# State-space outputs and taps moved between wide products, gate products four quarters apart, in a hybrid decoder layer on eight cores

## The chip, the cores and the metric

The kernel runs on all 8 cores of one Trainium2 chip, the same program on every core with its own slice of the work and without traffic between cores. The metric is the device time of the slowest core in microseconds. Engines: PE is TensorE, DVE is VectorE, ACT is ScalarE, POOL is GpSimd, SP is SyncE, whose queue issues most of the DMAs.

## The reference, cut to what matters

One decoder layer is applied to a prompt of 1024 tokens and to 8 groups of 4 new tokens. The parts that the change touches are the S5 branch (32 groups of 16 channels, 64 complex states each) and the gates of the RG-LRU branch:

```
proj = rms_norm(x) @ w_in          # columns: lru x | s5 u | q | k | v | 3 gates
# A: RG-LRU
r   = sigmoid(xc @ wr + br);  i = sigmoid(xc @ wi + bi)      # 12 blocks of 64x64
a   = exp(-8 softplus(-lam) r);  b = sqrt(1 - a^2) * i * xc
h_t = a_t h_{t-1} + b_t
# B: S5
s_t = A s_{t-1} + B u_t            # complex, diagonal
y_t = Re(C s_t) + D u_t;  z = gelu(y)
# C: dilated window attention;  then gated merge, w_out, MLP
```

## The kernel before

**The tape.** Each core computes for all 1028 tokens the 22 column tiles of `w_in` that need the whole sequence (4 of u, 6 of lru x, 12 of k and v). A tile is 8 steps over the depth; a step is 9 wide matmuls: three products of high and low parts (`w_hi xg_hi`, `w_hi xg_lo`, `w_lo xg_hi`), each on three pieces of 344 or 340 columns. `tape(n, part)` issues a quarter of a tile, 2 steps or 18 wide matmuls (L1637). Tile n writes PSUM banks 0 to 2 or 3 to 5 by its parity; weights have two slots as well. DVE then scales a finished tile into `stage` (L1276, L1278) and makes the low part of the weights of the next tile (`w_lo`, L1102), in `tape_turn`; ACT makes the high part (L752).

**What sets the order.** A list PROG is written out by ticks, a tick being a quarter of a tile (tick 4n + part). Every engine walks the same PROG and emits its own share of each item, so the place of an item in the list is its place in each engine's queue, and SP's DMAs belong to it too. Items of one tick follow that tick's quarter.

**The state-space work** goes in six chunks c (`S5_JS`: 3, 3, 3, 3, 2 and 2 pairs of groups), one per tile from tile 7 on, all in PSUM banks 6 and 7:
- `turn` (PE transposes, L1669; ACT copies to `wtt`, L885),
- `taps` (PE L1682 and L1686; ACT copies to `kpad`, L892; SP then issues 8 DMAs from `kpad` to `toep`, L613),
- `states` (PE L1700, reads `wtt` and `uch`; DVE scans, L1350 is the point where it has read PSUM, `s5_v_read`),
- `out` (PE L1715 with `toep` and L1719 with `rx`; ACT applies gelu, L897; once PE is done with chunk c, SP issues the 8 DMAs of `u_load(c + 2)` into `uch`, L558, which `states(c + 2)` waits for).

Turn, taps, states and out of chunk c stood at ticks 31, 32, 34 and 39, plus 4c.

**The LRU work** goes in six tiles m: `conv` (DVE), `gate_r` and `gate_i` (PE L1732, L1733, into the three banks that the running tape tile doesn't use; ACT tanh, L797 to L800), `gated` (DVE L1378, L1380), `root` (ACT L918, L919), `scan` (DVE, with the scan itself at L1393). `gate_r` stood at ticks 64, 69, 74, 79, 84 and 89, the last one behind the tape, which ends with tick 87. Then come the core's own products: six q and two gate tiles as whole fp32 products (L1766), and from the ninth on split ones (L1790, L1795), whose weights SP loads in a ring of four.

Of the kernel before, what the change touches and what calls it, by code (L numbers as in the profile page):

```python
# [171 lines left out]
VCOLS = C + 1  # L172
NL = T + CW - 1 + TS
# [16 lines left out]
for _c in range(S5_N):  # L190
    _t = S5_TICK + S5_STEP * _c
    _at(_t - 3, "turn", _c)
    _at(_t - 2, "taps", _c)
    _at(_t, "states", _c)
    _at(_t + S5_STEP + 1, "out", _c)
# [4 lines left out]
LRU_TICK, LRU_STEP = _t + 4, 5  # L200
for _m in range(T_XA):
    _t = LRU_TICK + LRU_STEP * _m
    _at(_t, "gate_r", _m, _t // 4)
    if _m:
        _at(_t, "scan", _m - 1)
    if _m + 1 < T_XA:
        _at(_t, "conv", _m + 1)
    _at(_t + 1, "gate_i", _m, (_t + 1) // 4)
    _at(_t + 3, "gated", _m)
    _at(_t + 3, "root", _m)  # L210
# [68 lines left out]
def hybrid_layer(nc, t):  # L279
    v, s, pe, gp = nc.vector, nc.scalar, nc.tensor, nc.gpsimd  # L280
    with ExitStack() as ctx:
# [250 lines left out]
        def _(sy):  # L532
# [63 lines left out]
            for item in PROG:  # L596
# [10 lines left out]
                elif name == "taps":  # L607
                    sy.wait_ge(s5_kpad, n + 1)
                    wait(sy, s5_out, n - 1)
                    for tau in range(L):  # L610
                        off = (L - 1 - tau) * GC
                        nj = S5_JS[n][1]
                        sy.dma_start(toep[tau * GC:(tau + 1) * GC, n % 2, 0:2 * nj], kpad[:, 0:2 * nj, off:off + P]).then_inc(toep_in[n % 2], 16)  # L613
                elif name == "out" and n + 2 < S5_N:
                    u_load(n + 2)
                elif name == "own" and LAST_TILE[n] < I_GLU:
                    weights_due(LAST_TILE[n])
                elif name == "pv":
# [122 lines left out]
        def _(act):  # L741
# [129 lines left out]
            for item in PROG:  # L871
# [14 lines left out]
                elif name == "taps":  # L886
# [4 lines left out]
                    for j in range(nj):  # L891
                        mm = s.activation(kpad[:, 2 * j:2 * j + 2, 7 * GC:], ps[32 * j:32 * j + GC, 6:8, 0:P], ACT.Copy)  # L892
                    mm.then_inc(s5_kpad, 1)
                elif name == "out":
# [725 lines left out]
        def _(te):  # L1620
# [11 lines left out]
            def tape_k(n, k):  # L1632

                b = n % 2
                for part, (w, x) in enumerate(((w_hi, xg_hi), (w_hi, xg_lo), (w_lo, xg_hi))):
                    for q, piece in enumerate(PIECES):
                        mm = pe.matmul(set_piece(b, q), w[:, b, k], x[:, k, piece], start=(k == 0 and part == 0), stop=(k == KD - 1 and part == 2))  # L1637
                return mm

            def tape(n, part):  # L1640
                if part == 0:
                    parts_made(te, n)
                    for bank in range(3 * (n % 2), 3 * (n % 2) + 3):
                        free(bank)
                for k in (2 * part, 2 * part + 1):
                    if n == 0:
                        te.wait_ge(x_lo, k + 1)
                    mm = tape_k(n, k)
                if part == 3:
                    mm.then_inc(mm_done, 1)  # L1650
# [22 lines left out]
            def taps(c):  # L1673
                j0, nj = S5_JS[c]
                columns = [slice(32 * j, 32 * j + GC) for j in range(nj)]
                te.wait_ge(s5_rx, c + 1)
                for bank in (6, 7):
                    free(bank)
                for part in range(2):
                    for a, rows in enumerate(halves):  # L1680
                        for j, out in enumerate(columns):
                            pe.matmul(ps[out, 6 + a, 0:P], bb[rows, part, j0 + j], rx[rows, c % 3, part, j, 0:L].rearrange("p t c -> p (t c)"),  # L1682
                                      start=(part == 0), stop=False)
                for a in range(2):
                    for j, out in enumerate(columns):
                        mm = pe.matmul(ps[out, 6 + a, 0:GC], ident[0:GC, 0:GC], diag[:, 2 * (j0 + j) + a], start=False, stop=True)  # L1686
                mm.then_inc(s5_taps, 1)
                read_by((6, 7), s5_kpad, c + 1)
# [16 lines left out]
            def outputs(c):  # L1705
# [7 lines left out]
                for j in range(nj):  # L1713
                    for a in range(2):
                        pe.matmul(out[j][a], toep[:, c % 2, 2 * j + a], uch[:, c % 2, 2 * j + a, own_chunks], start=(j == 0), stop=False)  # L1715
                for j in range(nj):
# [4 lines left out]
                mm.then_inc(s5_out, 1)  # L1721
# [195 lines left out]
            def total(bank, made, done, together=1):  # L1917

                free(bank)
                for k in range(KD):  # L1920
# [4 lines left out]
            SIDE_STEPS = {"turn": turn, "taps": taps, "states": states, "out": outputs, "scores": att_scores, "vT": att_values,  # L1925
                          "pT": att_turn, "pv": att_out}
            SAMPLE_STEPS = {"s_new": sample_new, "s_scores": sample_scores, "s_probs": sample_probs, "s_values": sample_values,
                            "s_out": sample_out}
            for item in PROG:
                name, n = item[:2]  # L1930
                if name == "tile":
                    tape(n, item[2])
# [150 lines left out]
```

## Time and profile before

| | us |
|---|---|
| median of 3 runs | 719.54 (717.74 to 725.0) |
| the profiled execution, its own time | 726.73 |
| its span on the slowest core (core 2) | 724.6 |
| spans of the 8 cores | 707.7 to 724.6 |
| PE busy | 633.9 (87% of the span) |
| DVE busy | 495.6 (68%) |
| ACT busy | 298.1 (41%) |

The trace is that of core 2. Times in it count from the start of its span, so the span and the run's own time differ by 2.1 us at the ends. The tape's tiles 8 to 14 with the state-space work lie at about 125 to 262 us, the tiles with the LRU work at 262 to 375, the first own products at 375 to 403.

### The profile page before, as it was taken

To read this page: it belongs to the slowest core of one execution; us is meant where nothing else is said; L and a number is where in the kernel's file an instruction comes from. 1 tells how busy PE (TensorE), PEld (TensorE's weight loads), DVE (VectorE), ACT (ScalarE), POOL (GpSimd) and SP (SyncE) were. 2 spreads that over 40 slices of the span, in tenths; PEclk is the share of its full clock that TensorE was granted. 3 is DMA by queue.
4 is the path that set the end of the run, shared out by engine and by line. 5 is a ranking of instruction groups with operands and counts; after the bars stand their busy time and mean duration, and the time that the engine had idled before them with its cause. 6 is when DMAs were issued, how large, how long until landed. Compare 5 with 4: busy or idle time off the path is not lost.

```text
span 724.6 us, 12153 instructions; the slowest of 8 cores (707.7 to 724.6 us)
## 1 busy us (share of the span) xinstructions
PE 633.9 (87%) x4816; PEld 576.3 (80%) x4816; DVE 495.6 (68%) x1017; ACT 298.1 (41%) x512; POOL 42.4 (6%) x64
## 2 busy tenths in 40 slices
PE   3798899697999998978896697999999879997995
PEld 3698899596989996867886556578999879887995
DVE  2977999899789616677686834234534579998773
ACT  4731001021111203856577443135621576776761
POOL 0000000000000030111103311111000000000000
PEclk9999899897999999998999896968999998886887
DMA  8604355312333363544349814343596879889820
GB/s 238 226 0 95 111 87 163 81 24 81 71 94 90 105 163 123 139 138 139 90 157 294 300 54 142 102 143 135 178 301 186 268 284 321 266 266 302 294 93 30
DMA packets 47351, 115.44 MB, mean 159 GB/s; under 512 B 10896, under 2 KB 20432, under 8 KB 47296
## 3 DMA queue, kind: packets, MB, share of 16 engines
q1 hardware_dynamic: 42816, 98.55, 44.3%
q0 software_dynamic: 4480, 16.12, 7.3%
q8 instruction: 38, 0.62, 0.4%
q14 instruction: 17, 0.14, 0.1%
HBM read 99.72 MB, written 12.84 MB: 155 GB/s over the span
## 4 chain that ended last, share of the span: by engine, by line
PE 48%; DVE 29%; issue 9%; ACT 7%; DMA 5%; SPq 1%; DVEq 0%; POOL 0%; ACTq 0%; POOLq 0%
PE ps L1637 16%; PE ps L1790 7%; PE ps L1766 6%; PE ps L1795 4%; DVE xc L1010 3%; PE ps L1851 2%; DMA x_raw<-in_x 2%; DVE w_lo L1102 2%; DVE xc L1393 2%; PE ps L1874 2%; PE ps L1895 1%; DVE w L1102 1%; DVE sums L1439 1%; DVE ext_lo L1102 1%; PE ps L1847 1%
## 5 line engine op out<-in xcount | busy, mean ns | idle before, releaser
L1637 PE MATMUL ps<-xg_hi,w_hi 128*128 128x344 f32 x528 | 122.0, 341 | 29.6 <-DVE w_lo L1102 19.6
L1637 PEld LDWEIGHTS ps<-xg_hi,w_hi 128*128 128x128 f32 x528 | 92.0, 200 | 33.4 <-DVE w_lo L1102 20.4
L1637 PE MATMUL ps<-xg_lo,w_hi 128*128 128x344 f32 x528 | 118.3, 335 | 0.0
L1637 PE MATMUL ps<-xg_hi,w_lo 128*128 128x344 f32 x528 | 115.7, 329 | 0.0
L1637 PEld LDWEIGHTS ps<-xg_lo,w_hi 128*128 128x128 f32 x528 | 94.7, 201 | 0.0
L1637 PEld LDWEIGHTS ps<-xg_hi,w_lo 128*128 128x128 f32 x528 | 93.1, 198 | 0.0
L752 ACT ACTIVATE w_hi<-w_raw 128x1024 fp32r<-128x1024 f32 x45 | 47.2, 1052 | 75.4 <-PE ps L1637 58.9
L1439 DVE TENSOR_REDUCE sums<-ps 128x132 f32<-128x264 f32 x64 | 27.5, 430 | 35.4 <-PE ps L1795 35.2
L1790 PE MATMUL ps<-h_hl,w_hi 128*128 128x264 f32 x200 | 34.5, 322 | 2.8 <-DVE w L1102 2.8
L1102 DVE TENSOR_TENSOR w<-w_raw,w_hi 128x1024 bf16<-128x1024 f32 x23 | 29.8, 1298 | 10.3 <-ACT w_hi L752 10.3
L1790 PEld LDWEIGHTS ps<-h_hl,w_hi 128*128 128x128 f32 x200 | 29.5, 217 | 4.3 <-issue 4.1
L897 ACT ACTIVATE yg<-ps 128x102 f32<-128x102 f32 (+1 forms) x6 | 1.5, 249 | 74.9 <-PE ps L1719 74.9
L1102 DVE TENSOR_TENSOR w_lo<-w_raw,w_hi 128x1024 fp32r<-128x1024 f32 x22 | 26.8, 1219 | 7.7 <-ACT w_hi L752 7.7
L1790 PE MATMUL ps<-hid_hl,ext_hi 128*128 128x264 f32 x176 | 31.3, 330 | 0.0
L1790 PEld LDWEIGHTS ps<-hid_hl,ext_hi 128*128 128x128 f32 x176 | 27.1, 230 | 0.2
L1102 DVE TENSOR_TENSOR ext_lo<-w_raw,ext_hi 128x1024 bf16<-128x1024 f32 x18 | 21.9, 1222 | 7.6 <-ACT ext_hi L752 7.3
L1102 DVE TENSOR_TENSOR ext_lo<-raw_h,ext_hi 128x1024 bf16<-128x1024 f32 x21 | 25.3, 1220 | 1.5 <-ACT ext_hi L752 1.4
L1790 PE MATMUL ps<-h_hl,ext_hi 128*128 128x264 f32 x144 | 24.2, 318 | 0.0
L752 ACT ACTIVATE ext_hi<-raw_h 128x1024 fp32r<-128x1024 f32 x21 | 21.9, 1051 | 4.9 <-PE ps L1795 3.5
L1010 DVE SCALAR_TENSOR_TENSOR xc<-lx,lru_par,xc 128x1031 f32<-128x1031 f32 x18 | 23.3, 1294 | 0.6
L1276 DVE TENSOR_TENSOR stage<-ps,rstd 128x688 f32<-128x688 f32 x18 | 15.7, 874 | 11.6 <-PE ps L1637 9.1
L664 POOL DMA_DIRECT2D lx<-out_keep x6 | 3.5, 588 | 342.3 <-DVEq L1516 265.3
(335 smaller groups left out, 1225.8 us busy)
## 6 DMA issues: line engine op xcount, KB each, us to landing
w_raw<-in_w SPq DMA_DIRECT2D x86, 512.0 KB, 5.3
raw_h<-in_w SPq DMA_DIRECT2D x35, 512.0 KB, 5.4
out_keep<-stage SPq DMA_DIRECT2D x18, 514.0 KB, 4.6
x_raw<-in_x SPq DMA_DIRECT2D x8, 514.0 KB, 10.9
raw_s<-in_w SPq DMA_DIRECT2D x7, 512.0 KB, 5.8
lx<-out_keep POOLq DMA_DIRECT2D x6, 512.0 KB, 5.2
stage<-out_keep POOLq DMA_DIRECT2D x6, 512.0 KB, 7.1
kv<-out_keep POOLq DMA_DIRECT2D x6, 512.0 KB, 4.8
```

The lines of the kernel that those rows point to most:

```text
L752: s.activation(flat(parts_of(i)[0])[:, 0:cols], raw(i)[:, 0:cols], ACT.Copy).then_inc(w_half, 1)
L1010: step(v.scalar_tensor_tensor(out=out, in0=a, scalar=x, in1=b, op0=op, op1=op2))
L1102: v.tensor_tensor(lo, raw(i)[:, 0:cols], hi.bitcast(F32), ALU.subtract).then_inc(low_weight, 1)
L1276: v.tensor_tensor(row[:, 0:688].rearrange("p (b n) -> p b n", b=2), ps[:, 3 * b:3 * b + 2, 0:344], rstd[:, 0:688].rearrange("p (b n) -> p ...
L1393: step(v.tensor_tensor_scan(out=x[:], data0=a[:], data1=b[:], initial=0.0, op0=ALU.mult, op1=ALU.add))
L1439: v.tensor_reduce(sums[:, e % SUMS], got, AXIS.X, ALU.add).then_inc(own_sum, 1)
L1637: mm = pe.matmul(set_piece(b, q), w[:, b, k], x[:, k, piece], start=(k == 0 and part == 0), stop=(k == KD - 1 and part == 2))
L1766: mm = pe.matmul(ps[:, BANK[e], 0:M], w[:, w0 + k], WHOLE[kind][:, k], start=(k == 0), stop=(k == kts - 1))
L1790: pe.matmul(ps[:, BANK[e], 0:2 * M], w_h[:, w0 + k], hl[:, KD * x + k].rearrange("p a n -> p (a n)"), start=(x == 0 and k == 0), stop=False)
L1795: mm = pe.matmul(ps[:, BANK[e], 0:M], w_l[:, w0 + k], whole[:, KD * x + k], start=False, stop=(x == len(parts) - 1 and k == kts - 1))
L1851: mm = pe.matmul(out[:, cols], vn[0:k, 4 * c + x, rows], pt[0:k, a, P * (2 + c) + RQ * x:P * (2 + c) + RQ * x + RQ], start=False, stop=(c ...
L1874: mm = pe.matmul(ps[0:HQ, bank, cols], sq48[:, h], rhs, start=(h == 0), stop=(h == HP - 1))
```

## The change

Outputs and taps become generators that yield after each small step; `tape` draws one step after each wide matmul of the following quarter, except the first three of its even step (15 places, for 9 output and 6 tap steps). What ACT and SP do for them gets items of its own, `taps_kept` and `out_kept`. Taps use columns of their own in banks 6 and 7. In the table, with c the chunk:

| | tick before | tick now |
|---|---|---|
| turn c | after 31 + 4c | after 33 + 4c |
| taps c on PE | after 32 + 4c | within 32 + 4c |
| taps c on ACT and SP (8 DMAs to `toep`) | 32 + 4c | 32 + 4c |
| states c | after 34 + 4c | after 34 + 4c |
| out c on PE, c < 4 | after 39 + 4c | within 40 + 4c, ahead of taps c + 2 |
| out c on ACT and SP (8 DMAs to `uch`), c < 4 | 39 + 4c | 40 + 4c, behind those of taps c + 2 |
| out 4, out 5 | after 55, after 59 | within 56, within 59 |
| `gate_r` m | 64, 69, 74, 79, 84, 89 | 64, 69, 73, 77, 81, 85 |

```diff
@@ schedule
-    _at(_t - 3, "turn", _c)
-    _at(_t - 2, "taps", _c)
+    if _c >= 2:
+        _at(_t - 3, "out", _c - 2)
+    _at(_t - 3, "taps", _c)
+    _at(_t - 2, "taps_kept", _c)
+    if _c >= 2:
+        _at(_t - 2, "out_kept", _c - 2)
+    _at(_t - 1, "turn", _c)
     _at(_t, "states", _c)
-    _at(_t + S5_STEP + 1, "out", _c)
+_at(_t + 1, "out", S5_N - 2)
+_at(_t + 2, "out_kept", S5_N - 2)
+_at(_t + 4, "out", S5_N - 1)
+_at(_t + 5, "out_kept", S5_N - 1)
...
-LRU_TICK, LRU_STEP = _t + 4, 5
-for _m in range(T_XA):
-    _t = LRU_TICK + LRU_STEP * _m
+GATE_TICKS = [_t + 4 + x for x in (0, 5, 9, 13, 17, 21)]
+for _m, _t in enumerate(GATE_TICKS):
@@ SP
-                elif name == "taps":
+                elif name == "taps_kept":
                     sy.wait_ge(s5_kpad, n + 1)
...
-                elif name == "out" and n + 2 < S5_N:
+                elif name == "out_kept" and n + 2 < S5_N:
                     u_load(n + 2)
@@ PE, tape
+                small = (None for steps in beside for _ in steps)
                 for k in (2 * part, 2 * part + 1):
...
+                    for x, (w, xg) in enumerate(((w_hi, xg_hi), (w_hi, xg_lo), (w_lo, xg_hi))):
+                        for q, piece in enumerate(PIECES):
+                            mm = pe.matmul(set_piece(b, q), w[:, b, k], xg[:, k, piece], start=(k == 0 and x == 0),
+                                           stop=(k == KD - 1 and x == 2))
...
+                            if k % 2 or x:
+                                next(small, None)
+                for _ in small:
+                    pass
@@ PE, taps
-                for bank in (6, 7):
-                    free(bank)
+                if c < 2:
+                    free(6)
+                    free(7)
...
-                            pe.matmul(ps[out, 6 + a, 0:P], bb[rows, part, j0 + j], rx[rows, c % 3, part, j, 0:L].rearrange("p t c -> p (t c)"),
-                                      start=(part == 0), stop=False)
+                            pe.matmul(ps[out, 6 + a, TAPS_AT:TAPS_AT + P], bb[rows, part, j0 + j],
+                                      rx[rows, c % 3, part, j, 0:L].rearrange("p t c -> p (t c)"), start=(part == 0), stop=False)
+                        yield
```

SP's queue around tile 10, before. `uch` is loaded by `u_load(2)`, `toep` filled from `kpad` for chunk 2; `out_keep` is the store of a scaled tile:

```order
L546 DMA out_keep<-stage 128x1028 [waits scaled]
L558 DMA uch<-tmp_u_d 16x6x128 [waits s5_out]
L558 DMA uch<-tmp_u_d 16x6x128 x7
L539 DMA w_raw<-in_w 128x1024 [waits low_weight]
L613 DMA toep<-kpad 16x6x128 [waits s5_out,s5_kpad]
L613 DMA toep<-kpad 16x6x128 x7
L546 DMA out_keep<-stage 128x1028 [waits scaled]
```

The same place now (the lines of the file have moved by 8):

```order
L554 DMA out_keep<-stage 128x1028 [waits scaled]
L547 DMA w_raw<-in_w 128x1024 [waits low_weight]
L621 DMA toep<-kpad 16x6x128 [waits s5_out,s5_kpad]
L621 DMA toep<-kpad 16x6x128 x7
L566 DMA uch<-tmp_u_d 16x6x128 [waits s5_out]
L566 DMA uch<-tmp_u_d 16x6x128 x7
L554 DMA out_keep<-stage 128x1028 [waits scaled]
```

The eight loads of `uch` moved from ahead of the weight load to behind the eight copies to `toep`, and the first of those waits for the end of the taps.

PE at the border of tiles 9 and 10, before (wide matmuls, then output, then turn, each in a block):

```order
L1637 MATMUL ps<-xg_hi,w_lo 128x344 x2
L1637 MATMUL ps<-xg_hi,w_lo 128x340
L1715 MATMUL ps<-uch,toep 128x17 x6
L1719 MATMUL ps<-st,rx 128x17 x12
L1669 MATMUL ps<-ident,wt 128x128 x6
L1637 MATMUL ps<-xg_hi,w_hi 128x344 x2
```

Now, inside the first quarter of tile 10 (L1654 is a wide matmul, L1732 and L1737 are the output's):

```order
L1654 MATMUL ps<-xg_hi,w_hi 128x344 x2
L1654 MATMUL ps<-xg_hi,w_hi 128x340
L1654 MATMUL ps<-xg_lo,w_hi 128x344
L1732 MATMUL ps<-uch,toep 128x17 x2
L1654 MATMUL ps<-xg_lo,w_hi 128x344
L1732 MATMUL ps<-uch,toep 128x17 x2
L1654 MATMUL ps<-xg_lo,w_hi 128x340
L1732 MATMUL ps<-uch,toep 128x17 x2
L1654 MATMUL ps<-xg_hi,w_lo 128x344
L1737 MATMUL ps<-st,rx 128x17 x2
```

The output's 18 small matmuls now stand in nine pairs between wide ones, the taps' 18 follow in six threes, and the turn comes a quarter later. (The profile shows each of these small fp32 matmuls as two.)

PE at the end of the tape, before (L1732 and L1733 are a gate product, L1766 the own products in whole fp32):

```order
L1637 MATMUL ps<-xg_hi,w_lo 128x340
L1766 MATMUL ps<-h_own,w_raw 128x132 x16
L1732 MATMUL ps<-xc_112,lru_w 64x512 x4
L1733 MATMUL ps<-xc_112,lru_w 128x7
L1766 MATMUL ps<-h_own,w_raw 128x132 x8
L1732 MATMUL ps<-xc_112,lru_w 64x512 x4
L1733 MATMUL ps<-xc_112,lru_w 128x7
L1766 MATMUL ps<-h_own,w_raw 128x132 x40
```

Now (L1752 and L1753 are a gate product, L1786 the own ones):

```order
L1752 MATMUL ps<-xc_112,lru_w 64x512 x4
L1753 MATMUL ps<-xc_112,lru_w 128x7
L1654 MATMUL ps<-xg_hi,w_hi 128x344 x2
L1654 MATMUL ps<-xg_hi,w_hi 128x340
L1654 MATMUL ps<-xg_lo,w_hi 128x344 x2
L1654 MATMUL ps<-xg_lo,w_hi 128x340
L1654 MATMUL ps<-xg_hi,w_lo 128x344 x2
L1654 MATMUL ps<-xg_hi,w_lo 128x340
L1654 MATMUL ps<-xg_hi,w_hi 128x344 x2
L1654 MATMUL ps<-xg_hi,w_hi 128x340
L1654 MATMUL ps<-xg_lo,w_hi 128x344 x2
L1654 MATMUL ps<-xg_lo,w_hi 128x340
```

Both gate products of the last LRU tile moved from between the first own products into the last tape tile, whose fourth quarter ends the tape behind them.

## Rows read from the trace of the kernel before

**Rows 1.** Windows of core 2 by stage: PE, PEld, DVE, ACT, POOL busy, clock, DMA share
```profile
124.85:262.28 137.43, 124.24 (x1049) 117.49 (x1048) 110.15 (x243) 22.43 (x38) 0.00 (x0) 0.91 0.31 81
...
375.05:402.81 27.76, 19.30 (x150) 17.05 (x149) 17.91 (x26) 20.79 (x39) 7.25 (x12) 0.94 0.88 261
```

**Rows 2.** Chain that ended last, state-space stage: start, us, what
```profile
167.66 2.67 PE ps L1715 x12
...
190.66 1.48 PE ps L1715 x12
192.15 1.47 PE ps L1719 x24
...
194.04 0.85 PE ps L1669 x6
194.89 4.35 PE ps L1637 x18
200.02 5.86 PE ps L1637 x36
```

**Rows 3.** Timeline of PE, state-space stage: start, us, line, count [idle before]
```profile
141.32 2.85 PE L1700 MATMUL ps<-uch,wtt 128*64 128x129 f32 x24 [6.24 <-issue]
...
179.13 0.64 PE L1682 MATMUL ps<-rx,bb 64*16 64x128 f32 x24
179.70 0.27 PE L1686 MATMUL ps<-diag,ident 16*16 16x16 f32 x12
185.76 1.54 PE L1700 MATMUL ps<-uch,wtt 128*64 128x129 f32 x24
...
243.12 1.10 PE L1700 MATMUL ps<-uch,wtt 128*64 128x129 f32 x16
```

**Rows 4.** Timeline of ACT, copies to `kpad` of chunk 2
```profile
180.03 1.15 ACT L892 ACTIVATE kpad<-ps 16x256 f32<-16x256 f32 x3 [3.26 <-PE ps L1686]
```

**Rows 5.** Timeline of SP's queue, chunk 2: start, us until the last is issued
```profile
173.05 3.62 SPq L558 DMA_DIRECT2D uch<-tmp_u_d  x8
...
181.21 5.10 SPq L613 DMA_DIRECT2D toep<-kpad  x8
```

**Rows 6.** The tile `uch`, its DMAs from issue to landing, all 48
```profile
DMA to landing us min/median/max: 1.8/2.3/5.5
```

**Rows 7.** Timeline of DVE, its first read of each chunk's states
```profile
164.42 0.56 DVE L1038 TENSOR_TENSOR t<-ph,ps 128x384 f32<-128x384 f32 x1
...
187.42 0.56 DVE L1038 TENSOR_TENSOR t<-ph,ps 128x384 f32<-128x384 f32 x1 [2.90 <-PE ps L1700]
```

**Rows 8.** Chain that ended last, LRU stage: ACT's root and DVE's scans (L1393)
```profile
318.18 1.07 ACT lb L919
...
322.27 2.32 DVE xc L1393
...
341.50 2.32 DVE xc L1393
...
397.28 2.32 DVE xc L1393
```

**Rows 9.** Timeline of PE, LRU stage and first own products
```profile
323.17 1.09 PE L1732 MATMUL ps<-xc,lru_w 64*64 64x512 f32 x8 [3.24 <-ACT la L800]
...
327.23 1.20 PE L1637 MATMUL ps<-xg_hi,w_hi 128*128 128x344 f32 x3 [2.65 <-ACT lx L800]
...
375.05 3.76 PE L1766 MATMUL ps<-h_own,w_raw 128*128 128x132 f32 x32
...
396.63 3.59 PE L1766 MATMUL ps<-h_own,w_raw 128*128 128x132 f32 x16 [4.62 <-DMA w_raw<-in_w]
402.81 1.76 PE L1790 MATMUL ps<-h_hl,w_hi 128*128 128x264 f32 x8 [2.59 <-DVE w L1102]
```

**Rows 10.** Timeline of SP's queue at the end of the tape
```profile
376.92 0.34 SPq L546 DMA_DIRECT2D out_keep<-stage  x1
377.30 25.72 SPq L539 DMA_DIRECT2D w_raw<-in_w  x10
```

More of the change, by code:

```diff
@@ L172 @@
 VCOLS = C + 1
+TAPS_AT = 512 - P
 NL = T + CW - 1 + TS
@@ L885, in _ @@
                     s.activation(wtt[:, :, 0:nj].rearrange("p a j m -> p a (j m)"), ps[:, 6:8, 0:nj * P], ACT.Copy).then_inc(s5_wtt, 1)
-                elif name == "taps":
+                elif name == "taps_kept":
                     j0, nj = S5_JS[n]
@@ L891, in _ @@
                     for j in range(nj):
-                        mm = s.activation(kpad[:, 2 * j:2 * j + 2, 7 * GC:], ps[32 * j:32 * j + GC, 6:8, 0:P], ACT.Copy)
+                        mm = s.activation(kpad[:, 2 * j:2 * j + 2, 7 * GC:], ps[32 * j:32 * j + GC, 6:8, TAPS_AT:TAPS_AT + P], ACT.Copy)
                     mm.then_inc(s5_kpad, 1)
-                elif name == "out":
+                elif name == "out_kept":
                     j0, nj = S5_JS[n]
@@ L1630, in read_by, with tape @@
                     reader[bank] = (sem, value)
-            def tape_k(n, k):
+            def tape(n, part, beside):
                 b = n % 2
[L1635 to L1640, printed above, removed]
                 if part == 0:
                     parts_made(te, n)
-                    for bank in range(3 * (n % 2), 3 * (n % 2) + 3):
+                    for bank in range(3 * b, 3 * b + 3):
                         free(bank)
+                small = (None for steps in beside for _ in steps)
                 for k in (2 * part, 2 * part + 1):
@@ L1647, in tape @@
                         te.wait_ge(x_lo, k + 1)
-                    mm = tape_k(n, k)
-                if part == 3:
-                    mm.then_inc(mm_done, 1)
+                    for x, (w, xg) in enumerate(((w_hi, xg_hi), (w_hi, xg_lo), (w_lo, xg_hi))):
+                        for q, piece in enumerate(PIECES):
+                            mm = pe.matmul(set_piece(b, q), w[:, b, k], xg[:, k, piece], start=(k == 0 and x == 0),
+                                           stop=(k == KD - 1 and x == 2))
+                            if part == 3 and k == KD - 1 and x == 2 and q == 2:
+                                mm.then_inc(mm_done, 1)
+                            if k % 2 or x:
+                                next(small, None)
+                for _ in small:
+                    pass
                 if n == 1 and part == 1:
@@ L1681, in taps @@
                         for j, out in enumerate(columns):
-                            pe.matmul(ps[out, 6 + a, 0:P], bb[rows, part, j0 + j], rx[rows, c % 3, part, j, 0:L].rearrange("p t c -> p (t c)"),
-                                      start=(part == 0), stop=False)
+                            pe.matmul(ps[out, 6 + a, TAPS_AT:TAPS_AT + P], bb[rows, part, j0 + j],
+                                      rx[rows, c % 3, part, j, 0:L].rearrange("p t c -> p (t c)"), start=(part == 0), stop=False)
+                        yield
                 for a in range(2):
                     for j, out in enumerate(columns):
-                        mm = pe.matmul(ps[out, 6 + a, 0:GC], ident[0:GC, 0:GC], diag[:, 2 * (j0 + j) + a], start=False, stop=True)
-                mm.then_inc(s5_taps, 1)
-                read_by((6, 7), s5_kpad, c + 1)
+                        mm = pe.matmul(ps[out, 6 + a, TAPS_AT:TAPS_AT + GC], ident[0:GC, 0:GC], diag[:, 2 * (j0 + j) + a], start=False, stop=True)
+                    if a:
+                        mm.then_inc(s5_taps, 1)
+                    yield
+                if c < 2:
+                    read_by((6, 7), s5_kpad, c + 1)
             def states(c):
@@ L1715, in outputs @@
                         pe.matmul(out[j][a], toep[:, c % 2, 2 * j + a], uch[:, c % 2, 2 * j + a, own_chunks], start=(j == 0), stop=False)
+                    yield
                 for j in range(nj):
@@ L1720, in outputs @@
                                            st[rows, c % 2, part, j, VCOLS - OC:VCOLS], start=False, stop=(part == 1 and j == nj - 1))
-                mm.then_inc(s5_out, 1)
+                        if j == nj - 1 and part == 1:
+                            mm.then_inc(s5_out, 1)
+                        yield
                 read_by((6, 7), s5_y, c + 1)
@@ L1923, in total @@
                 mm.then_inc(done, 1)
-            SIDE_STEPS = {"turn": turn, "taps": taps, "states": states, "out": outputs, "scores": att_scores, "vT": att_values,
+            SIDE_STEPS = {"turn": turn, "states": states, "scores": att_scores, "vT": att_values,
                           "pT": att_turn, "pv": att_out}
@@ L1928, in _ @@
                             "s_out": sample_out}
+            beside = []
             for item in PROG:
@@ L1931, in _ @@
                 if name == "tile":
-                    tape(n, item[2])
+                    tape(n, item[2], beside)
+                    beside = []
+                elif name == "out":
+                    beside.append(outputs(n))
+                elif name == "taps":
+                    beside.append(taps(n))
                 elif name in ("gate_r", "gate_i"):
```

## The prediction, made before the changed kernel ran

> **What bounds the kernel now.** I read the windows by stage first, then the chain of waits, then the timelines of PE, DVE and SP around one chunk. In the state-space stage PE is busy 124.24 of 137.43 us and DVE 110.15, at a granted clock of 0.91 [rows 1]: the two numbers to compare there are the first and the third. Both engines are nearly full, and the chain changes between them. One chunk on PE is: states 1.54 us, a quarter of 2.8 to 2.9 (36 wide matmuls take 5.86 with the tail of the last), output 1.48 + 1.47, turn 0.85, a quarter that takes 4.35 for 18 wide matmuls where 2.9 would do, taps 0.86 and two quarters 5.86 [rows 2, 3]. The 4.35 us quarter is TensorE at half its clock: 1.2 in place of 2.4 GHz, behind 4 us of small matmuls. DVE's first reads of two chunks lie 23.0 us apart, 2.9 of them its wait for PE, so its own work is some 20.1 us [rows 7]. In the LRU stage the scans come 19.2 us apart [rows 8]: DVE and ACT pass one tile back and forth, and PE waits for both [rows 9].
>
> **Chunks 0 and 1.** PE waits 6.24 us ahead of states 0 for DVE's tables [rows 3]; that stays. DVE's read of chunk 1 at 164.42 [rows 7] stays too. Output 0 must wait until DVE has read chunk 1's states out of banks 6 and 7; it started at 167.66 [rows 2] and can't start earlier, but it now stands 4 wide matmuls into tile 10, so PE has done those by then. From 167.7: 14 wide matmuls 2.2 us, output 2.9, taps 0.86 (0.64 and 0.27, overlapping [rows 3]), and 2.1 for the half clock after the wait, gives an end of the taps at 175.8. Before it was 179.97 [rows 3]. Gain 4.2 us.
>
> **The loads of `uch`, the term that decides.** SP's order is now: eight copies `kpad` to `toep`, then eight loads of `uch`, in tick 40 for chunk 2. The copies need `kpad`, so the taps. From the end of the taps, 179.97, before: ACT's copies end at 181.18 [rows 4], 1.2 us later; the eight copies take 5.10 us to issue [rows 5] (5.14 with the gap behind them); the eighth `uch` load starts 3.2 us after the first, as eight take 3.62 [rows 5]; and it lands 2.3 us after its issue [rows 6]. Sum: 1.2 + 5.14 + 3.2 + 2.3 = 11.85 us. States can't start before. PE's own way there is a quarter, the turn (0.85 less what it overlaps with the next quarter) and a quarter: 2.8 + 0.6 + 2.8 = 6.2 us. So PE waits 5.6 us ahead of states 2 and 3. For the chunks of two pairs the ACT copies are two instead of three, some 0.4 us less, and I estimate 0.3 less for the landing of smaller loads: 11.1 against 6.0, a wait of 5.1 us ahead of states 4 and 5. Before, the loads were issued right behind the output, 12.7 us ahead of states 2 (173.05 [rows 5] to 185.76 [rows 3]), and nobody waited. The four waits sum to 21.4 us. Behind the waiting states stand on PE all further wide matmuls, and on DVE the chunk's scans and the next tables, so there is no cover: the loop states, quarter, output and taps, copies, loads, states is serial.
>
> **The rule against this.** The copies' issue of 5.10 us and their place ahead of the loads are the whole loss, and the transfer itself is 2.3 us [rows 5, 6]. The Trainium skill (DMA: Bandwidth & Descriptors, Issuing engines are not separate DMA queues) says that the time a sequencer takes to start DMAs is usually small beside the DMA itself. By that the wait would nearly vanish. The rows show the opposite for these small ones, so I take the rows; the case in which the loads come in time is a rival below.
>
> **What comes behind such a wait.** After 6.24 us of waiting states 0 took 2.85 us where states 2 took 1.54 [rows 3], and a cold quarter is 4.35 for 2.9 [rows 2]. I count 1.3 + 1.4 = 2.7 us behind each wait (2.3 for a two-pair chunk, whose states took 1.10 warm [rows 3]). What goes away: the cold quarters behind two of the turns (1.4 each), as the waits now put them elsewhere, and the turn's wait for gelu, the 0.4 us between 193.6 and 194.04 [rows 2], four times.
>
> **Small matmuls between wide ones.** Standing alone, output 1 costs 2.95 us [rows 2]. Between wide matmuls, either some of it hides, at most the first weight load of nine steps, or the switches to part of the array cost (taps start 0.1 us later behind a wide matmul than the next wide one would): from -0.9 to +1.1 us per chunk. I take 0, as the block's own row is the nearest, and keep both ends, four times. The Trainium skill (TensorE: Matmul & The Clock Gate, Step-by-step: what each phase is for) says that weight loads are pulled ahead of running matmuls; by it the lower end would hold, some 4 us less in all, which changes the size and not the sign.
>
> **The state-space sum.** The four waiting states start at (before in brackets, the first and the last of them in [rows 3]): chunk 2, 175.8 + 11.85 = 187.7 (185.76). Chunk 3: + states 2.85, cold quarter 4.2, quarter with output and taps 2.8 + 2.9 + 0.9 = 6.6, loads 11.85 = 25.5, at 213.2 (205.8). Chunk 4: + 13.65 + 11.1, at 237.9 (224.1). Chunk 5: + 1.95 + 4.2 + 6.55 + 11.1 = 23.8, at 261.7 (243.12). That is 18.6 us late, and its own cold states and quarter add 2.3: **+21 us**. Outputs 4 and 5 cost the same inside a quarter as behind it. DVE needs only 20.1 us of a 25 us loop, so it doesn't add.
>
> **The LRU gates.** The chain there isn't PE's. From ACT's root at 319.25 [rows 8] DVE does scan, conv, scaling, low weights and gated, then ACT the next root: 19.2 us, with or without a tick less on PE. A tile on PE needs four quarters, some 11.4 us, and two gate products of 1.4, 14 in all. Moving `gate_r` forward gives nothing, since ACT takes its tanh only behind the root: PE waited 3.24 us for that ahead of `gate_i`, and 2.65 for the tanh of `gate_i` ahead of the next tile [rows 9]. Now the first becomes some 6 us in tile 18 and 3 to 4 in the later ones, followed by a cold quarter, and the second goes. `gate_i` can't go before 323.17 [rows 9], 3.9 us behind the root; with its 1.4 and a quarter of 4.1, mostly cold, tile 19 starts at 328.6. Tiles 20 and 21 follow at 19.2 us each, 347.8 and 367.0. The last root comes 18.1 behind the one before, since no low weights are made any more, so the tape ends at 385.1, not at 375.05 [rows 9]: +10 for PE. The last scan ends about 2 us earlier than the one of 397.28 [rows 8], as all six tiles run at the pace of 19.2.
>
> **Behind the tape.** SP can't load the next weights until DVE has scaled the last tile: 376.92 before [rows 10], now about 386.4. Eight own products take 15 us without waits, so by PE alone the split products would start near 401 to 403.5, against 402.81 [rows 9]. But DMA was 88% busy from 375 to 403 [rows 1], and PE waited 4.62 us for weights [rows 9]. If the same bytes need the same 26 us behind SP's release, they start at 412. Bounds -2 (the scans' gain alone) and +9.5; I take **+5**, between PE's way and the DMAs', since the loads no longer meet gate products.
>
> **Sum.** 21 + 5 = +26 us on the profiled execution's 726.7, so 752.7; its own time lies 7.2 above the median, and on the median of 719.54 it is **745 us**.
>
> **The rivals.**
> (a) The loss is smaller: half of the cold time doesn't appear (-5), small matmuls hide (-4) and the tail gives -1 in place of +5: 745 - 15 = 730. For it: weight loads overlap already in the wide products. Chance 0.11.
> (b) The loss is larger: the mixed quarters themselves fall to half clock (a third of wide work in the output's part; +1.5 in four) and the tail is DMA bound (+4.5): 755; with three more such quarters about 760. For it: 4 us of small matmuls already did this [rows 2]. Chance 0.14.
> (c) Faster: the `uch` loads land in time. The mechanism is SP's pace. Sixteen issues must fit into 6.2 - 1.2 - 2.3 = 2.7 us, so it decides at 0.17 us each; the rows show 0.45 and 0.64 [rows 5]. Then output waits and cold quarters vanish, DVE's 20.1 us would pace the stage (-4), and the scans give 2: 713.5. Chance 0.05.
> (d) No change, 717 to 725: loads in time, and the tail takes back +5. It also stands for the change not acting as written. Chance 0.04.
> The forecast, 734 to 756, has the remaining 0.66.
>
> **How the numbers follow.** The range is 731 to 757: it holds the forecast and about half each of (a) and (b). A change of under 1% (7 us) is about what a measurement can't tell from none. Faster 0.05, same 0.04, slower 0.91.
>
> **What the trace after would show.** PE idle 5 to 6 us ahead of states 2 to 5, put down to the DMA of `uch`; SP issuing `uch` right behind `toep`; DVE's reads 24 to 26 us apart. Tile 15 some 20 us later. In the LRU stage scans every 19.2 us, PE waiting for ACT's tanh of `gate_r` four times, 17 us in all. Wrong would be: no wait for `uch`; a tape end less than 5 us later against the first scan; or clock losses that appear although PE doesn't wait.

## The result and the profile after

The changed kernel takes **785.6 us** (median, 781.61 to 787.25) against 719.48 before (717.74 to 725.0): ratio **1.0897**, 95% interval 1.0824 to 1.0969. The prediction was 745, between 731 and 757: the sign was right, the loss is 66 us where 25 were forecast. In some executions of any of these kernels the cores of one die run at a lower granted clock and take some per cent longer: ratios and their intervals leave such executions out, the medians in us hold them, and every ratio is to the kernel before as it was measured beside that kernel.

The profile after is that of core 6, span 782.6 us. Its windows by stage, with the borders of [rows 1] (start of tile 8, start of tile 15, end of the tape, first split product); columns as there:

```profile
124.10:316.80 192.70, 164.54 (x1050) 135.45 (x1049) 108.79 (x242) 23.45 (x39) 0.00 (x0) 0.77 0.26 59
316.80:443.50 126.70, 109.09 (x626) 93.23 (x625) 83.72 (x102) 72.77 (x87) 19.80 (x35) 0.88 0.43 126
443.50:470.80 27.30, 17.48 (x130) 16.84 (x128) 12.26 (x17) 8.78 (x25) 6.70 (x11) 0.87 0.89 263
```

The state-space stage takes 192.7 us against 137.43 [rows 1], 55 more where 21 were forecast. DVE has the same work as before, 109 us. PE is *busier*: 164.54 against 124.24 us for the same number of matmuls. So only part of the loss is waiting: PE is busy some 40 us longer with the same matmuls, part of it because the granted clock fell from 0.91 to 0.77. From tile 15 to the end of the tape it is 126.7, against 112.8 before (262.3 to 375.05 [rows 1]), and behind the tape 27.3 against 27.76. As medians over the eight cores of each trace the stage takes 190.0 us (188.3 to 192.9) against 136.8 (135.6 to 138.8), tile 15 to the end of the tape 123.3 against 110.6, and from there to the first split product 26.0 against 27.8. What follows is shorter in the changed kernel's trace, 310.7 against 316.7, so the stages don't add up to the 66 us exactly.

First what was forecast. The timeline of PE, its states of chunks 2 to 5, the answer to [rows 3]:

```profile
194.20 2.85 PE L1717 MATMUL ps<-uch,wtt 128*64 128x129 f32 x24 [5.77 <-issue]
...
229.99 2.85 PE L1717 MATMUL ps<-uch,wtt 128*64 128x129 f32 x24 [7.90 <-issue]
...
261.11 1.10 PE L1717 MATMUL ps<-uch,wtt 128*64 128x129 f32 x16 [2.60 <-issue]
...
292.38 1.99 PE L1717 MATMUL ps<-uch,wtt 128*64 128x129 f32 x16 [5.33 <-issue]
```

The four waits are 5.77, 7.90, 2.60 and 5.33, in sum 21.6 us; the prediction had 21.4. On the other seven cores they sum to 13.8 to 19.0. The states of successive chunks start 35.8, 31.1 and 31.3 us apart, where the prediction had 25.5, 24.7 and 23.8. SP's queue for chunk 3, the answer to [rows 5]:

```profile
215.07 5.11 SPq L621 DMA_DIRECT2D toep<-kpad  x8
220.23 3.88 SPq L566 DMA_DIRECT2D uch<-tmp_u_d  x8
```

The copies begin when the taps are read, and the loads stand behind them. The tile `uch` gives the landing, the answer to [rows 6]:

```profile
DMA to landing us min/median/max: 1.9/2.6/6.2
```

The last load is out by 224.1 and states start at 229.99, so the 7.90 us wait holds a slow landing, near the 6.2 of the maximum.

Now what was not forecast. The chain that ended last, inside the first quarter of tile 11, where output and taps stand between wide matmuls; the answer to [rows 2]:

```profile
200.80 0.35 PE ps L1732 x4
201.15 0.25 PE ps L1654
201.40 0.35 PE ps L1732 x4
...
202.61 0.33 PE ps L1737 x4
202.94 0.36 PE ps L1654
203.29 0.33 PE ps L1737 x4
...
206.13 0.55 PE ps L1737 x4
206.67 0.58 PE ps L1654
207.25 0.54 PE ps L1737 x4
...
213.67 0.18 PE ps L1700 x6
213.84 4.77 PE ps L1654 x18
...
222.09 7.90 issue
```

Read it by differences of start times. One wide matmul with one step of `toep` (L1732) comes every 0.60 us (200.80 to 201.40), one with a step on 64 rows (L1737) every 0.68 (202.61 to 203.29), and from some 204.4 on every 1.12 (206.13 to 207.25): the clock has fallen to its lower level, 1.2 GHz, *inside* the quarter, in which PE waits for nobody. The granted clock is 0.96 from 200.0 to 204.4 and 0.50 from there to 213.84. The quarter goes from about 200.0 to 213.84, 13.8 us where the prediction had 6.6, and the 18 wide matmuls of the next one take 4.77. The timeline of PE's weight loads beside the taps of chunk 0, at full clock, shows where a step on part of the rows loses time:

```profile
124.48 0.19 PEld L1654 LDWEIGHTS ps<-xg_lo,w_hi 128*128 128x128 f32 x1
124.89 0.12 PEld L1695 LDWEIGHTS ps<-rx,bb 64*16 64x16 f32 x6 [0.21 <-issue]
125.22 0.19 PEld L1654 LDWEIGHTS ps<-xg_lo,w_hi 128*128 128x128 f32 x1 [0.21 <-issue]
125.57 0.12 PEld L1695 LDWEIGHTS ps<-rx,bb 64*16 64x16 f32 x6 [0.17 <-issue]
125.91 0.19 PEld L1654 LDWEIGHTS ps<-xg_lo,w_hi 128*128 128x128 f32 x1 [0.21 <-issue]
```

At each passage from a 128*128 tile of the array to a 64*16 one and back the weight loads stand idle for 0.17 to 0.21 us: the next one isn't started under the running matmul. By contrast, the loads of wide matmuls alone come three in every 0.47 us with no idle time. The Trainium skill (TensorEngine Tiling (Array Packing), Key Properties) says that changing the tiling mode, and not just the tile, drains TensorE. These rows agree; where short matmuls on 64*128 or 16*16 stand ahead of the change back to 128*128, the timeline marks no idle time.

LRU stage: PE's waits from tile 15 to the first split product (us in total, times, longest), the answer to [rows 9], and the first and last of the scans of [rows 8]:

```profile
PE ps L1752 <- ACT la L808: 13.1, 4, 6.1
PE ps L1786 <- DMA w_raw<-in_w: 7.5, 2, 4.2
PE ps L1752 <- DVE stage L1286: 4.4, 1, 4.4
```

```profile
359.46 2.30 DVE L1401 TENSOR_TENSOR_SCAN xc<-la,lb 128x1031 f32<-128x1031 f32 x1
378.68 2.30 DVE L1401 TENSOR_TENSOR_SCAN xc<-la,lb 128x1031 f32<-128x1031 f32 x1
...
453.83 2.31 DVE L1401 TENSOR_TENSOR_SCAN xc<-la,lb 128x1031 f32<-128x1031 f32 x1
```

Scans come 19.2 us apart, and PE waits four times for the tanh of `gate_r`, 13.1 us (forecast: 17).

### The profile page after: what moved, and what is told of

It is laid out like the page before. It is cut to its first block, busy times and chain, and to the rows that moved or that the text cites. A ratio compares the mean times of both kernels' runs of the same rounds, so it can differ in the third digit from the quotient of the medians.

```text
span 782.6 us, 12149 instructions; the slowest of 8 cores (764.2 to 782.6 us)
## 1 busy us (share of the span) xinstructions
PE 663.9 (85%) x4816; PEld 579.5 (74%) x4816; DVE 494.6 (63%) x1017; ACT 299.0 (38%) x512; POOL 43.5 (6%) x64
## 4 chain that ended last, share of the span: by engine, by line
PE 50%; DVE 24%; issue 11%; DMA 7%; ACT 6%; SPq 1%; DVEq 0%; POOL 0%; ACTq 0%; POOLq 0%
PE ps L1654 19%; PE ps L1786 6%; PE ps L1810 6%; PE ps L1815 3%; DMA w_raw<-in_w 2%; DVE xc L1018 2%; PE ps L1871 2%; DMA x_raw<-in_x 2%; DVE w_lo L1110 2%; PE ps L1737 2%; PE ps L1894 2%; PE ps L1717 1%; PE ps L1915 1%; DVE sums L1447 1%; DVE ext_lo L1110 1%
## 5 line engine op out<-in xcount | busy, mean ns | idle before, releaser
L1654 PE MATMUL ps<-xg_hi,w_hi 128*128 128x344 f32 x528 | 131.2, 358 | 26.1 <-DVE w_lo L1110 20.3
L1654 PE MATMUL ps<-xg_lo,w_hi 128*128 128x344 f32 x528 | 129.4, 349 | 0.0
L1654 PE MATMUL ps<-xg_hi,w_lo 128*128 128x344 f32 x528 | 128.0, 345 | 0.0
L1654 PEld LDWEIGHTS ps<-xg_hi,w_hi 128*128 128x128 f32 x528 | 96.8, 210 | 30.7 <-DVE w_lo L1110 21.2
L1654 PEld LDWEIGHTS ps<-xg_lo,w_hi 128*128 128x128 f32 x528 | 99.0, 208 | 4.3 <-issue 4.1
L1654 PEld LDWEIGHTS ps<-xg_hi,w_lo 128*128 128x128 f32 x528 | 96.7, 204 | 4.7 <-issue 4.1
L1046 DVE TENSOR_TENSOR t<-ph,ps 128x384 f32<-128x384 f32 (+1 forms) x18 | 8.6, 507 | 48.7 <-PE ps L1717 48.4
L1717 PE MATMUL ps<-uch,wtt 128*64 128x129 f32 x128 | 13.2, 379 | 25.9 <-issue 25.9
L1752 PE MATMUL ps<-xc,lru_w 64*64 64x512 f32 x96 | 16.8, 776 | 17.6 <-ACT la L808 13.1
L1717 PEld LDWEIGHTS ps<-uch,wtt 128*64 128x64 f32 x128 | 11.2, 197 | 27.4 <-issue 27.4
L1284 DVE TENSOR_TENSOR stage<-ps,rstd 128x688 f32<-128x688 f32 x18 | 15.7, 874 | 21.5 <-PE ps L1654 19.0
L900 ACT ACTIVATE kpad<-ps 16x256 f32<-16x256 f32 x16 | 6.0, 376 | 57.2 <-PE ps L1700 57.1
L1110 DVE TENSOR_TENSOR ext_lo<-raw_h,ext_hi 128x1024 bf16<-128x1024 f32 x21 | 25.1, 1213 | 1.4 <-ACT ext_hi L760 1.4
```

The costliest lines, as they stand in the source:

```text
L1110: v.tensor_tensor(lo, raw(i)[:, 0:cols], hi.bitcast(F32), ALU.subtract).then_inc(low_weight, 1)
L1284: v.tensor_tensor(row[:, 0:688].rearrange("p (b n) -> p b n", b=2), ps[:, 3 * b:3 * b + 2, 0:344], rstd[:, 0:688].rearrange("p (b n) -> p ...
L1654: mm = pe.matmul(set_piece(b, q), w[:, b, k], xg[:, k, piece], start=(k == 0 and x == 0), stop=(k == KD - 1 and x == 2))
L1717: mm = pe.matmul(ps[rows, 6 + part, VCOLS * j:VCOLS * (j + 1)], wtt[:, part, j, rows], uch[:, c % 2, 2 * j + a, 0:VCOLS], start=True, stop ...
L1752: pe.matmul(ps[halves[a ^ q], 3 * b + q, :], lru_w[rows, m, cols], xc[m % 2][rows, 512 * q:512 * q + 512], start=True, stop=True)
```

## The experiments

**Loads of `uch` first.** The order of SP's queue alone:

```diff
                 elif name == "taps_kept":
+                    if n >= 2:
+                        u_load(n)
                     sy.wait_ge(s5_kpad, n + 1)
...
-                elif name == "out_kept" and n + 2 < S5_N:
-                    u_load(n + 2)
```

> The changed kernel with one thing changed: SP issues a chunk's eight `uch` loads ahead of its eight `toep` copies, so they no longer stand behind the taps. Theory 1 (the wait for `uch`): PE's 21.6 us ahead of states 2 to 5 go, and what is cold behind them with it: about 760 us, 755 if all of the cold time goes. Theory 2 (the interleaved quarters themselves cost, by the trace some 6.7 us each in four): these quarters stay at 12 to 13 us, the rest of the loss of the stage stays, and the time is 760 to 766. A third: DVE or ACT takes over the wait and nothing is gained: 780. Below 750 would say that the half clock in the mixed quarters came from the waits.

Measured: 765.36 us, ratio to before 1.062 (1.0511 to 1.073). By the ratios that is 2.8% of 719.5 less than the changed kernel, 20 us. PE's waits in the stage (core 3) and the stage's window:

```profile
PE ps L1717 <- issue: 4.3, 1, 4.3
```

```profile
124.00:289.00 165.00, 159.07 (x1050) 130.75 (x1049) 108.83 (x242) 23.45 (x39) 0.00 (x0) 0.81 0.27 68
```

Of five waits ahead of states one is left, the one for DVE's tables that was there before. The stage is still 165 us with PE busy for 159 (163.8 as the median of the cores): the first quarters of tiles 11 to 13 stay at 12.0 to 13.7 us, and in them the clock still falls, to 0.69 to 0.72 on the median. So the half clock in them does not come from the waits for `uch`. These waits are real and cost some 20 us, and most of the loss lies elsewhere: 765 us is what the theory of the interleaved quarters gave (760 to 766), where that of the waits gave 755 to 760.

**The small steps in one block.** `tape` draws no step between wide matmuls, so all of them come behind the last one of the same quarter; the loads stay late:

```diff
-                            if k % 2 or x:
-                                next(small, None)
```

> The changed kernel with one thing changed: the small steps of outputs and taps are issued in one block behind the last wide matmul of the same quarter, not one between each two. Theory 2 (switching between wide and small matmuls costs, and the clock falls with it): the four mixed quarters go from 13.3 to some 6.6 us, and the quarters behind them are warm: 27 to 35 us less, 750 to 758. Theory 1 (the `uch` wait causes the cold quarters): nothing or up to 5 us less, 780 to 785, as the wait stays.

Measured: 751.79 us, ratio 1.046 (1.031 to 1.061): 31 us less than the changed kernel. PE's waits in the stage and its window, core 0:

```profile
PE ps L1715 <- issue: 27.3, 5, 6.2
```

```profile
124.90:277.80 152.90, 123.77 (x1051) 117.92 (x1049) 110.28 (x244) 23.23 (x38) 0.00 (x0) 0.89 0.31 73
```

PE's busy time is back at 123.8 us on this core, that of before, with the same matmuls in the same quarters, and the five waits stay (27.3 us). Core 0 is the quickest of the eight here. Over all of them the stage takes 152.8 to 168.4 us, median 159.9, with PE busy for 123.7 to 140.8: behind the waits some cores still run at a lower clock (0.76 and 0.78 over the stage on cores 7 and 6). On the medians the block takes 30.1 us off the stage and the order of the loads 26.2.

**Both.** Loads first and steps in a block.

> The changed kernel with both: `uch` loads ahead of the `toep` copies, and the small steps in one block behind the quarter's wide matmuls. If both costs are real and independent, 785 - 21 - 31 = 733, of which the new gate ticks make up 5 to 13. If one was hidden by the other, the pair gives more than the sum, down to 725; if DVE or the loads of another queue bound the stage, 740 or more.

Measured: 735.99 us, ratio 1.0137 (0.9903 to 1.037, a wide interval). The window of the stage, core 6:

```profile
126.70:254.90 128.20, 118.99 (x1050) 112.53 (x1048) 110.07 (x244) 23.22 (x38) 0.00 (x0) 0.95 0.46 89
```

The stage takes 128.2 us, 9 *less* than the 137.43 of before; on the medians 128.9 against 136.8, 8 less. Both together take 61.1 us off the stage, and the two alone 56.3 in sum, so the two costs are largely separate. The timeline of PE around the small steps of one quarter:

```profile
189.72 1.48 PE L1730 MATMUL ps<-uch,toep 128*128 128x17 f32 x12 [0.71 <-DVEq L1358]
191.13 1.52 PE L1735 MATMUL ps<-st,rx 64*128 64x17 f32 x24
192.58 0.64 PE L1693 MATMUL ps<-rx,bb 64*16 64x128 f32 x24
```

Six steps on 64 rows of the output take 1.45 us here (191.13 to 192.58), 0.24 each. With 0.16 for a wide matmul that makes 0.40 where the mixed quarter has 0.68 at full clock: 0.28 us for each such step that stands between two wide matmuls. A step with `toep` takes 0.47 in the block (189.72 to 191.13, three steps), 0.63 with a wide matmul, and 0.60 in the mixed quarter: it costs nothing there. A quarter with output and taps has 12 steps on part of the rows, by this an estimated 3.4 us; the rest of the 7.2 us above the forecast, 3.8, is then the fallen clock.

**The gate products alone.** The kernel before, with the new ticks:

```diff
-LRU_TICK, LRU_STEP = _t + 4, 5
-for _m in range(T_XA):
-    _t = LRU_TICK + LRU_STEP * _m
+GATE_TICKS = [_t + 4 + x for x in (0, 5, 9, 13, 17, 21)]
+for _m, _t in enumerate(GATE_TICKS):
```

> The kernel before with one thing changed: the gate products of the LRU tiles at ticks 64, 69, 73, 77, 81, 85. It isolates the second part of the change. The prediction counted +5 us for it (bounds -2 and +9.5): 725. The trace of the changed kernel, from the start of tile 15 to the first product behind the tape, reads +13.5 against before: by that 733, unless part of it is what the late state-space stage carries over. A rival: the later stages take it back, and it is 720.

Measured: 732.84 us, ratio 1.0181 (1.0068 to 1.0295), so 13 us with an interval of 5 to 21. Windows from tile 15 to the end of the tape and to the first split product, core 3; the waits of PE there; SP's release and the last scan:

```profile
262.20:388.80 126.60, 109.32 (x629) 93.46 (x628) 82.54 (x100) 72.84 (x88) 19.79 (x35) 0.88 0.48 126
388.80:412.70 23.90, 15.72 (x131) 15.08 (x129) 11.68 (x17) 8.85 (x25) 6.70 (x11) 0.92 0.89 264
```

```profile
PE ps L1731 <- ACT la L799: 13.2, 4, 6.1
```

```profile
390.48 0.34 SPq L545 DMA_DIRECT2D out_keep<-stage  x1
```

```profile
399.22 2.31 DVE L1392 TENSOR_TENSOR_SCAN xc<-la,lb 128x1031 f32<-128x1031 f32 x1
```

The four waits of 13.2 us are those of the changed kernel (13.1). The tape ends 13.7 us later than before (388.8 against 375.05 [rows 9]), SP is released at 390.48 against 376.92 [rows 10], and behind that DMA is 89% busy: the first split product comes at 412.7 instead of 402.8 [rows 9], 9.9 us late. Core 3 has the longest LRU stage of the eight (118.2 to 126.6, median 122.1 against 110.6 before, 11.4 more); from tile 15 to the first split product the median is 9.7 us more. The last scan didn't come earlier (399.22, 397.28 in [rows 8]).

**All three undone.** Loads first, steps in a block, gate products five quarters apart; what stays of the change is the order: output and taps in one place, the turn one quarter ahead of states.

```diff
-GATE_TICKS = [_t + 4 + x for x in (0, 5, 9, 13, 17, 21)]
+GATE_TICKS = [_t + 4 + x for x in (0, 5, 10, 15, 20, 25)]
```

> The changed kernel with all three costs undone: `uch` loads first, small steps in a block behind the quarter's wide matmuls, gate products five quarters apart as before. What is left of the change is the order (output and taps ahead of the turn, the turn one quarter ahead of states) and the taps' own columns. In the trace with the first two undone the stage from tile 8 to tile 15 took 128.6 us against 136.9 before, 8 us less; if the gates give back what they cost alone, this is 712 (ratio 0.99). If that 8 us only makes the LRU stage wait, or DMA bounds what is behind the tape, 720.

Measured: **714.59 us, ratio 0.9876 (0.9828 to 0.9925)**, 1.2% below the kernel before: small, but the interval lies below 1. Windows of core 4:

```profile
124.20:252.40 128.20, 119.01 (x1050) 112.75 (x1048) 110.05 (x244) 23.21 (x38) 0.00 (x0) 0.95 0.40 88
252.40:366.30 113.90, 101.54 (x608) 89.42 (x607) 76.53 (x92) 61.27 (x74) 19.27 (x34) 0.91 0.50 136
```

The stage keeps its 9 us (median 128.3), and the LRU stage is that of before (113.9 against 112.8). The gain sits in tile 9, which takes 15.7 us on the median where it took 26.2: before, output 0 stood at its end, and PE waited there for DVE to read chunk 1's states and then took 2.67 us for what takes 1.48 in "both":

```profile
167.66 2.67 PE L1715 MATMUL ps<-uch,toep 128*128 128x17 f32 x12 [4.47 <-DVEq L1350]
```

The step from "both" to this one is 2.6% by the ratios, some 19 us, more than the 13 of the gates alone; the interval of "both" is wide enough to hold the difference.

**Which small steps cost.** Three kernels, all with the loads first and the new gate ticks. In one the steps with `toep` (128*128 tiles) stand between wide matmuls, and the others in a block each, by leaving out the yields of the other loops:

```diff
                         if j == nj - 1 and part == 1:
                             mm.then_inc(s5_out, 1)
-                        yield
+                yield
```

> The changed kernel with the `uch` loads first; between wide matmuls stand only the output's steps with `toep` (weights of all 128 rows), while the steps on half the rows (the rest of the output, the taps) go in one block each. Theory 2a (a step on half the rows between two full ones costs, since the two halves no longer overlap with each other or with the load of weights): tile 8 to 15 takes 129 to 134 us and the time is 736 to 742, as with all in blocks. Theory 2b (any small work between wide matmuls costs, by the clock that falls): the two to three toep steps of a chunk cost their share too, 135 to 140 and 745.

In the next it is the reverse:

```diff
                         pe.matmul(out[j][a], toep[:, c % 2, 2 * j + a], uch[:, c % 2, 2 * j + a, own_chunks], start=(j == 0), stop=False)
-                    yield
+                yield
```

> The other way round: the toep steps in one block, every step on half the rows (six to ten of a mixed quarter's steps, and all six of the taps) between two wide matmuls; `uch` loads first. Theory 2a: nearly all of the cost is back, tile 8 to 15 in 158 to 164 us and 760 to 765. Theory 2b: less than that, about 150 us and 750.

In the third the steps are the same as in the changed kernel, three at a time:

```diff
-                            if k % 2 or x:
-                                next(small, None)
+                            if (k % 2 or x) and q == 2:
+                                for _ in range(3):
+                                    next(small, None)
```

> The changed kernel with the `uch` loads first and the same small steps in the same quarters, but three steps behind every third wide matmul: five changes between wide and small in a quarter where there were fifteen. If each change costs (about 0.27 us warm, 0.4 at half clock), a third of the 35 us stays: tile 8 to 15 in about 140 us, 747. If it is each small step that costs, wherever it stands in the quarter: 160 us, 763. If it is the mean share of small work in the quarter that lowers the clock, also near 160.

The stage's window in the three, in this order (cores 3, 5 and 7):

```profile
125.30:259.00 133.70, 123.06 (x1049) 115.10 (x1048) 108.92 (x242) 23.44 (x39) 0.00 (x0) 0.91 0.33 84
```

```profile
123.60:288.30 164.70, 158.68 (x1051) 130.15 (x1050) 108.88 (x242) 23.44 (x39) 0.00 (x0) 0.81 0.27 68
```

```profile
124.70:267.70 143.00, 133.47 (x1049) 119.67 (x1049) 108.82 (x242) 23.46 (x39) 0.00 (x0) 0.87 0.32 79
```

One core stands for a kernel poorly here, so the table has medians over the eight cores, set beside the 128.9 us (128.2 to 130.4) of the stage with all steps in blocks behind the quarter. "Places" are the spots between two wide matmuls at which steps on part of the rows stand, over the whole stage (counted in the order: 12 in each of four quarters, 6 in two and 4 in two where they stand singly). The kernel with blocks has 8 itself, one a quarter. The last column leaves out tile 10, of which more below.

| kernel | time, ratio | stage (range) | places | us above 128.9 | without tile 10: places beyond the blocks', us above, per place |
|---|---|---|---|---|---|
| loads first | 765.36, 1.062 | 163.8 (162.5 to 164.9) | 68 | 35.0 | 49, 25.1, 0.51 |
| half rows between | 767.16, 1.0584 (1.0526 to 1.0643) | 164.6 (163.8 to 165.6) | 68 | 35.8 | 49, 25.1, 0.51 |
| three at a time | 740.10, 1.0219 (1.0167 to 1.0271) | 144.0 (141.6 to 147.3) | 24 | 15.2 | 13, 7.5, 0.58 |
| `toep` between | 739.04, 1.0164 (1.009 to 1.0237) | 137.0 (133.7 to 139.7) | 12 | 8.1 | 3, 3.3, 1.1 |

The cost goes with the number of places, not with the number of small matmuls, which is the same in all: "three at a time" was expected at 140 us of stage and 747 by the changes, and at 160 and 763 by the single steps. The other 16 places, at which only `toep` steps stand, cost nothing that shows beside these: "half rows between" has them in blocks and takes as long as "loads first". For few places the account is less clean. "`toep` between" was expected at 129 to 134 us of stage if only steps on half the rows cost, and at 135 to 140 if any small step does; its median of 137.0 lies in the second range, its time of 739 in the first, and three places are too few to carry 3.3 us at 0.5 each.

Part of every row is another cost, which only tile 10 has. Its output 0 can't start until DVE has read chunk 1's states. In the block at the end of the quarter PE waits 0.7 us for that at most, but with the output's steps early in the quarter it waits 1.4 to 3.0 in all four kernels (in the changed kernel 1.6 to 2.4), and much of the quarter then runs at half clock (granted 0.60 to 0.65 over it, against 0.90 with blocks). "`toep` between", core 3:

```profile
168.21 0.85 PE L1731 MATMUL ps<-uch,toep 128*128 128x17 f32 x4 [2.92 <-DVEq L1358]
```

This quarter takes 14.8 us there on the median, where the kernel with blocks has 8.0, though it has only two places. Tile 10 alone thus holds 5.4 of the 8.1 us of "`toep` between", 8.1 of the 15.2 of "three at a time" and 10 to 12 of the 35 of the other two.

The weight loads of "`toep` between", core 3, in tile 11:

```profile
190.73 0.19 PEld L1654 LDWEIGHTS ps<-xg_lo,w_hi 128*128 128x128 f32 x1
190.84 0.57 PEld L1731 LDWEIGHTS ps<-uch,toep 128*128 128x128 f32 x4
191.34 0.19 PEld L1654 LDWEIGHTS ps<-xg_lo,w_hi 128*128 128x128 f32 x1
...
192.30 1.42 PEld L1736 LDWEIGHTS ps<-st,rx 64*128 64x128 f32 x24 [0.17 <-issue]
```

Between tiles of one shape a load follows the other without idle time, though the matmuls themselves are as small; at the change to 64*128 there is 0.17 us again.

## Why the prediction was wrong

**What failed** is the step "Small matmuls between wide ones": -0.9 to +1.1 us per chunk, taken as 0. It measured +7.2 us in the quarter of tile 11 with output and taps (13.8 against 6.6), 6.5 and 6.1 in those of tiles 12 and 13, and less in the ones with taps or output alone; together 31 us (by the steps in a block) to 35 us (the same with the loads first). The step took the output's block from [rows 2] and spread it, as if a small matmul cost the same wherever it stands. For the steps with `toep`, on the full array, it does; for those on part of the rows it doesn't. That such steps run on other shapes, 64*16 and 16*16 beside 128*128, was in sight in [rows 3], but no row of before shows many changes in a row, and the bound of 0.1 us was read at single borders, behind which a block of 12 or 24 matmuls follows. The weight loads of wide matmuls do run ahead (0.47 us for three, no idle time), and at a change of shape they don't, so what the prediction drew from the Trainium skill (TensorE: Matmul & The Clock Gate, Step-by-step: what each phase is for) was no support for the lower end.

**The rival (b)** had the place right and the size wrong: +1.5 us in each mixed quarter for the half clock. The clock did fall there, and stayed low for part of the next quarter (4.77 us), but its cost came on top of that of the changes: by the estimate above 3.4 + 3.8 in one quarter.

**The loads of `uch`** were the right mechanism: SP's queue is as described, 5.11 + 3.88 us of issue, and 20 us came back when only their place in it was changed. The rule of the Trainium skill (DMA: Bandwidth & Descriptors, Issuing engines are not separate DMA queues) that issue is usually small beside the DMA does not hold for these sixteen small ones, against 2.6 us to landing, and the measurement decides. But that the four waits sum to 21.6 where 21.4 were forecast is in part luck. Single waits were off by up to 2.5, the other cores have 13.8 to 19.0, and on the core shown two misses cancel: behind the taps of chunk 3 states could start after 16.15 us (213.84 to 229.99) where 11.85 were counted, one landing being near 6, and PE's own way there took 8.25 (the cold quarter of 4.77, 0.65 and 2.82) where 6.2 were counted. And behind the shortest wait, 2.60 us, states took 1.10, as in a warm chunk, where 1.95 was counted.

**Chunks 0 and 1**, "Gain 4.2 us". By the order alone it is more: with both costs undone the stage is 8 to 9 us shorter than before, tile 9 by 10. In the changed kernel it is lost again: the taps of tile 10 end near 180.5, where the prediction had 175.8 and the kernel before 179.97, as the steps between wide matmuls take 13.6 us from 166.93 on where 8.1 were counted. That the rest of the change helps, which (c) built on, was sound; (c) failed on its condition, as SP never came near 0.17 us per issue.

**The LRU gates** were counted as +10 for the end of the tape and +5 at the first split product. Alone they gave +11.4 and +9.7 on the medians (+13.7 and +9.9 on core 3), and +13 us in all (5 to 21). The chain was as described: scans every 19.2 us, PE waiting for ACT's tanh four times (13.1 instead of 17 us). The term that missed is the tail: the value taken between PE's way and the DMAs' should have been near the DMAs' bound of +9.5. The bound itself assumed 26 us behind SP's release, as before (376.92 to 402.81), from a release at 386.4; on core 3 it was 22.2 from 390.48 on, so that it fits so closely is chance. The 2 us for an earlier last scan didn't come.

**The sum** by the ratios of one kernel after the other: loads 20, mixed quarters 31 to 35, gates 13 to 19, the order -9, in all 55 to 65 against 66 measured.

## What to carry to other kernels

Small matmuls between wide ones were free here where they used the array in the same shape, and dear where they didn't: each group on part of the rows cost 0.28 us at full clock, and with the fallen clock some 0.5 to 0.6 on the average. So keep such matmuls together in one block, and count the places at which they interrupt the wide ones, not the matmuls. Place the block where what it waits for is ready: early in tile 10's quarter it met DVE, at the end of it hardly. When work is moved together with its DMAs, look at what the queue now issues ahead of the ones that somebody waits for: sixteen small issues were 9 us. Read a stage on all eight cores before one is shown: with the steps in blocks and the loads late they differed by 16 us. And undo such a change part by part before giving it up: here the order alone is 1.2% faster, and three details hid it.

## What the runs showed of the hardware beyond that

The clock can fall under work that waits for nobody: in the quarter of tile 11 a pair of wide matmul and small step took 0.68 us at 202.61 and 1.12 us at 206.13, at the lower of the two levels, and what PE did in between was only to alternate between the shapes. The same matmuls in one block have a granted clock of 0.93 over the stage, against 0.82 with them between wide ones (medians, both with the loads first). What in the alternation lowers the clock these runs don't tell. At half clock the idle time at a change is longer too; weight loads of the changed kernel:

```profile
208.31 0.14 PEld L1695 LDWEIGHTS ps<-rx,bb 64*16 64x16 f32 x6 [0.30 <-issue]
208.86 0.29 PEld L1654 LDWEIGHTS ps<-xg_lo,w_hi 128*128 128x128 f32 x1 [0.41 <-issue]
```

0.30 and 0.41 us, against 0.17 to 0.21 at full clock.
